# A blockwise triangular inverse: the unit X turned by three full-width transposes, and the level masks multiplied by GpSimd

### What does this kernel compute?

```python
def step(S, inp):
    r_t, w_t, k_t, v_t, kk_t, a_t = inp
    sa = jnp.einsum('bhvk,bhk->bhv', S, -kk_t)
    S = (S * w_t[:, :, None, :] + sa[..., None] * (kk_t * a_t)[:, :, None, :]
         + v_t[..., None] * k_t[:, :, None, :])
    return S, jnp.einsum('bhvk,bhk->bhv', S, r_t)
...
S, o = lax.scan(step, S0, xs)
```

### What was edited?

A full-width turn, another order, and masks on GpSimd.

The turn of X in each pass was 12 products of 64x64 with the identity; it becomes three transposes of 128x128. TensorE's round becomes four products, four turns, four additions. ScalarE copies the pass's results (768 columns before) in two instructions, of 640 and 128 columns. The multiplication by the next level's mask goes from VectorE to GpSimd, with a semaphore of its own (`inv_m`), on which the next masked product waits. X is stored with its pairs in their natural order.

```diff
-        inv_out = [at(o + 2 * CM * C, 2, CM * C) for o in INV_AT]
+        inv_out = [at(o + 2 * CM * C, 2, 5 * C) for o in INV_AT]
+        inv_last = [at(o + 2 * CM * C + 10 * C, 2 * C) for o in INV_AT]
...
+        MASK_STEPS = [(i, j, lev) for i, j, lev in ALL_STEPS if lev + 1 < (SAMPLE_LEVELS if j == SAMPLE else LEVELS)]
+        MASK_AT = {(j, lev + 1): n + 1 for n, (_, j, lev) in enumerate(MASK_STEPS)}
+
+        def parity(v):
+            return v.rearrange("p (m a) v -> p a m v", a=2)
...
+            passes = [0, 0]
+            for i, j, lev in ALL_STEPS:
+                passes[lev > 0] += 1
+                if lev + 1 == levels(j):
+                    continue
+                if lev:
+                    pool.wait_ge(inv_yt, passes[1])
+                else:
+                    pool.wait_ge(inv_lsb, passes[0])
+                a = CONSTS["level"][0] + (lev + 1) * C
+                nc.gpsimd.tensor_tensor(inv_level[i], inv_all[i], over(consts[:, a:a + C], CM), ALU.mult).then_inc(inv_m, 1)
...
-            def quads(i, q, swapped, term):
-
-                for m in range(CM // 2):
-                    for c in (2 * m, 2 * m + 1):
-                        c0 = (q * (CM // 2) + m) * C
-                        for r in range(2):
-                            o = r ^ (c % 2) if swapped else r
-                            last = mm(banks[hp(o), 2 * i + c % 2, c0:c0 + C], *term(c, r), start=True, stop=True)
-                return last
-
-            def y_of(i, c, r):
-                return inv_out[i][hp(r), c % 2, (c // 2) * C:(c // 2 + 1) * C]
-
-            def t_of(i, c, r):
-                return inv_out[i][hp(r), c % 2, (CM // 2 + c // 2) * C:(CM // 2 + c // 2 + 1) * C]
-
             def inverse_first(i, j):
                 if j in BEFORE:
                     pe.wait_ge(inv_x, STEP_AT[BEFORE[j], LEVELS - 1])
-                quads(i, 0, False, lambda c, r: (KK[hp(r), c, cols(j)], A[hp(r), c, cols(j)]))
-                quads(i, 1, False, lambda c, r: (A[hp(r), c, cols(j)], KK[hp(r), c, cols(j)])).then_inc(inv_l, 1)
-
-            def inverse_turn(i, j, lev):
+                for q, (lhs, rhs) in enumerate(((KK, A), (A, KK))):
+                    for c in range(CM):
+                        c0 = (q * (CM // 2) + c // 2) * C
+                        for r in range(2):
+                            last = mm(banks[hp(r), 2 * i + c % 2, c0:c0 + C], lhs[hp(r), c, cols(j)], rhs[hp(r), c, cols(j)], start=True, stop=True)
+                last.then_inc(inv_l, 1)
+
+            def inverse_product(i, j, lev):
                 pe.wait_ge(inv_x, STEP_AT[j, lev - 1])
-                quads(i, 0, True, lambda c, r: (inv_level[i][hp(r), slot_of(c), :], xt_all[j][hp(r), slot_of(c), :]))
-                quads(i, 1, True, lambda c, r: (xt_all[j][hp(r), slot_of(c), :], ident[hp(r), hp(r)])).then_inc(inv_yt, 1)
+                pe.wait_ge(inv_m, MASK_AT[j, lev])
+                for c in range(CM):
+                    for r in range(2):
+                        mm(banks[hp(c % 2), 2 * i + r, c // 2 * C:(c // 2 + 1) * C], inv_level[i][hp(r), c, :], xt_all[j][hp(r), c, :], start=True, stop=True)
+
+            def inverse_turn(i, j):
+                for m in range(CM // 2):
+                    c0 = (3 + 2 * (m // 2)) * C
+                    last = nc.tensor.transpose(banks[:, 2 * i + m % 2, c0:c0 + 2 * C], flat(xt_all[j][:, 2 * m:2 * m + 2, :]), ident)
+                last.then_inc(inv_yt, 1)
+
+            def turned_block(i, m):
+                return inv_last[i] if m == 2 else inv_out[i][:, m, 3 * C:5 * C]
 
             ny = [0]
 
             def inverse_add(i):
                 ny[0] += 1
                 pe.wait_ge(inv_ytsb, ny[0])
-                quads(i, 0, True, lambda c, r: (t_of(i, c, r), y_of(i, c, r))).then_inc(inv_d, 1)
+                for c in range(CM):
+                    for q in range(2):
+                        last = mm(banks[hp(q), 2 * i + c % 2, c // 2 * C:(c // 2 + 1) * C],
+                                  turned_block(i, c // 2)[hp(c % 2), q * C:(q + 1) * C],
+                                  inv_out[i][hp(c % 2), q, c // 2 * C:(c // 2 + 1) * C], start=True, stop=True)
+                last.then_inc(inv_d, 1)
 
             for steps in ROUNDS:
                 for i, j, lev in steps:
                     if lev:
-                        inverse_turn(i, j, lev)
+                        inverse_product(i, j, lev)
                     else:
                         inverse_first(i, j)
+                for i, j, lev in steps:
+                    if lev:
+                        inverse_turn(i, j)
                 for i, j, lev in steps:
                     if lev:
                         inverse_add(i)
...
-            inverse_turn(3, SAMPLE, 1)
+            inverse_product(3, SAMPLE, 1)
+            inverse_turn(3, SAMPLE)
             first_states((2, 3))
             inverse_add(3)
...
-                    f(inv_out[i], pair_of(i), ACT.Copy).then_inc(inv_ytsb, 1)
+                    f(inv_out[i], banks[:, 2 * i:2 * i + 2, 0:5 * C], ACT.Copy)
+                    f(inv_last[i], banks[:, 2 * i, 5 * C:7 * C], ACT.Copy).then_inc(inv_ytsb, 1)
                 else:
                     act.wait_ge(inv_l, steps_out[0])
-                    f(halves(flat(inv_all[i])), pair_of(i, 1), ACT.Copy).then_inc(inv_lsb, 1)
+                    f(parity(inv_all[i]), pair4(i, 0), ACT.Copy).then_inc(inv_lsb, 1)
...
-                    link(v.tensor_tensor(split(xt_all[j]), pair4(i, 1), masked(const("level0_t")), ALU.mult))
-                    v.tensor_tensor(xt_all[j], xt_all[j], over(const("ids"), CM), ALU.add)
-                    v.tensor_tensor(inv_level[i], inv_all[i], level(1), ALU.mult).then_inc(inv_x, 1)
+                    link(v.tensor_tensor(parity(xt_all[j]), pair4(i, 1), masked(const("level0_t")), ALU.mult))
+                    v.tensor_tensor(xt_all[j], xt_all[j], over(const("ids"), CM), ALU.add).then_inc(inv_x, 1)
                     return
                 count[1] += 1
-                if lev + 1 < levels(j):
-                    dve.wait_ge(inv_yt, count[1])
-                    v.tensor_tensor(inv_level[i], inv_all[i], level(lev + 1), ALU.mult)
                 dve.wait_ge(inv_d, count[1])
-                v.tensor_tensor(halves(flat(xt_all[j])), pair_of(i, 1), halves(flat(xt_all[j])), ALU.add).then_inc(inv_x, 1)
+                v.tensor_tensor(parity(xt_all[j]), pair4(i, 0), parity(xt_all[j]), ALU.add).then_inc(inv_x, 1)
 
             dve.wait_ge(factors_ready, 1)
             for steps in ROUNDS:
```

More of the change, by code:

```diff
@@ L291, in trunk @@
         BEFORE = {4: 0, 5: 1, 6: 2, 7: 3, SAMPLE: 7}
[L293 to L300, removed]
+        ALL_STEPS = [x for r in ROUNDS for x in r] + [(3, SAMPLE, lev) for lev in range(SAMPLE_LEVELS)]
+        MASK_STEPS = [(i, j, lev) for i, j, lev in ALL_STEPS if lev + 1 < (SAMPLE_LEVELS if j == SAMPLE else LEVELS)]
+        MASK_AT = {(j, lev + 1): n + 1 for n, (_, j, lev) in enumerate(MASK_STEPS)}
+        def parity(v):
+            return v.rearrange("p (m a) v -> p a m v", a=2)
         def pair4(i, q):
@@ L466, in trunk @@
         kk_scaled, kk_decayed, k_shrunk, shifted = [sem(n) for n in ("kk_scaled", "kk_decayed", "k_shrunk", "shifted")]
-        inv_l, inv_lsb, inv_yt, inv_ytsb, inv_d, inv_x = [sem(n) for n in (
-            "inv_l", "inv_lsb", "inv_yt", "inv_ytsb", "inv_d", "inv_x")]
+        inv_l, inv_lsb, inv_yt, inv_ytsb, inv_d, inv_x, inv_m = [sem(n) for n in (
+            "inv_l", "inv_lsb", "inv_yt", "inv_ytsb", "inv_d", "inv_x", "inv_m")]
         s0_in, s0_t, s0_ready = sem("s0_in"), sem("s0_t"), sem("s0_ready")
@@ L964, in _ @@
             first_states((4, 5))
-            inverse_turn(3, SAMPLE, 2)
+            inverse_product(3, SAMPLE, 2)
+            inverse_turn(3, SAMPLE)
             inverse_add(3)
@@ L1043, in _ @@
                     pe.wait_ge(o_sb, n)
-                pairs(7, lambda c, q: xt_all[j][hp(q), slot_of(c), :], lambda c, q: u_buf[hp(q), c, :]).then_inc(sa_psum, 1)
+                pairs(7, lambda c, q: xt_all[j][hp(q), c, :], lambda c, q: u_buf[hp(q), c, :]).then_inc(sa_psum, 1)
                 if n:
```

### What did one profiled run look like?

How to read it: one execution, slowest core, us unless ns; L and a number is a source line. 1 busy time by engine, 2 the same in 40 slices (tenths; PEclk the granted TensorE clock), 3 DMA queues, 4 the chain that set the end, 5 groups by cost and what they waited for, 6 DMA issues and landing times.

```text
span 1940.9 us, 39484 instructions
## 1 busy us (share of the span) xinstructions
PE 1750.7 (90%) x18224; PEld 1607.0 (83%) x18224; DVE 814.9 (42%) x1183; ACT 586.7 (30%) x943; POOL 22.4 (1%) x37
## 2 busy tenths in 40 slices
PE   7999986679879899999999799878878999999995
PEld 6677775659859799999999799756457999999994
DVE  4546235545552544224433566244125543144433
ACT  4324023313353411122212422345434212222122
POOL 0000000000000000000000000100000000000000
PEclk9999999979989899999999999979988999999998
DMA  8221130001043244464322421441922322432111
GB/s 290 80 65 66 41 99 5 4 15 45 5 165 130 69 158 137 161 205 157 115 88 85 143 92 44 144 131 43 251 96 73 88 74 61 115 89 81 51 55 49
DMA packets 208820, 187.52 MB, mean 97 GB/s; under 512 B 13976, under 2 KB 199448, under 8 KB 207504
## 3 DMA queue, kind: packets, MB, share of 16 engines
q1 hardware_dynamic: 205440, 170.74, 28.8%
q0 software_dynamic: 3216, 14.26, 2.1%
HBM read 170.72 MB, written 41.13 MB: 109 GB/s over the span
## 4 chain that ended last, share of the span: by engine, by line
PE 63%; ACT 4%; DVE 3%; issue 1%; POOL 0%; DVEq 0%; ACTq 0%; POOLq 0%
PE banks L759 51%; PE banks L1335 3%; PE banks L1095 2%; ACT arena L1629 2%; PE banks L724 1%; PE banks L1293 1%; PE banks L1202 1%; PE banks L1262 1%; PE banks L1220 1%; PE banks L1364 1%; DVE arena_r L2207 0%; DVE arena L2231 0%; ACT arena_r L1769 0%; DVE arena L2251 0%; PE banks L1161 0%
## 5 line engine op out<-in xcount | busy, mean ns | idle before, releaser
L759 PE MATMUL banks<-arena_r 128*128 128x288 f32 x7440 | 1001.9, 297 | 12.9 <-DVE arena_r L2220 12.9
L759 PEld LDWEIGHTS banks<-arena_r 128*128 128x128 f32 x7440 | 996.8, 189 | 14.9 <-issue 13.1
L2207 DVE TENSOR_TENSOR arena_r<-ring,arena_r 128x2048 fp32r<-128x2048 f32 (+2 forms) x84 | 166.7, 1987 | 214.4 <-ACT arena_r L1769 214.4
L710 PE MATMUL banks<-arena,ring 128*128 128x288 f32 (+2 forms) x808 | 200.5, 410 | 0.9 <-ACT mkt L1491 0.7
L1769 ACT ACTIVATE arena_r<-ring 128x2048 fp32r<-128x2048 f32 (+2 forms) x84 | 140.0, 1669 | 199.4 <-PE banks L759 199.3
L710 PEld LDWEIGHTS banks<-arena,ring 128*128 128x128 f32 (+2 forms) x808 | 151.2, 188 | 49.0 <-issue 1.0
L1095 PE MATMUL banks<-consts,arena 128*128 128x128 f32 (+3 forms) x548 | 82.3, 293 | 42.5 <-DVE arena L2254 12.9
L1095 PEld LDWEIGHTS banks<-consts,arena 128*128 128x128 f32 (+3 forms) x548 | 62.4, 151 | 64.5 <-DVE arena L2254 13.3
L1438 ACT ACTIVATE arena<-banks 128x576 f32<-128x576 f32 (+1 forms) x65 | 42.0, 648 | 227.3 <-PE banks L759 110.0
L2287 DVE TENSOR_TENSOR qmem<-banks,qmem 128x576 f32<-128x576 f32 x44 | 33.3, 758 | 168.2 <-PE banks L759 168.1
L1629 ACT ACTIVATE arena<-banks 128x512 f32<-128x512 f32 (+3 forms) x142 | 69.5, 525 | 94.4 <-PE banks L1095 61.5
(11 more groups left out here) (234 smaller groups left out, 1513.2 us busy)
## 6 DMA issues: line engine op xcount, KB each, us to landing
ring<-in_w_ffn_in SPq DMA_DIRECT2D x88, 512.0 KB, 5.1
ring<-in_w_ffn_out SPq DMA_DIRECT2D x32, 704.0 KB, 4.5
out<-in_cache_win_g SPq DMA_DIRECT2D x16, 1016.0 KB, 7.5
ring<-in_a_w_in SPq DMA_DIRECT2D x10, 1024.0 KB, 5.2
arena<-in_cache_win_g SPq DMA_DIRECT2D x80, 128.0 KB, 5.5
arena<-in_cache_mem SPq DMA_DIRECT2D x16, 512.0 KB, 5.0
arena<-in_cache_win_g SPq DMA_DIRECT2D x16, 512.0 KB, 4.7
out<-in_cache_win_g SPq DMA_DIRECT2D x8, 1008.0 KB, 7.6
```

Source lines behind the costliest of these rows:

```text
L710: last = mm(banks[0:m, s + a, 0:HALF], w[0:parts, k, c0:c0 + m], x[0:parts, k, a * HALF:(a + 1) * HALF], start=(k == 0), stop=(k == nk - 1))
L759: last = mm(banks[:, s + a, 0:HALF], w[i][:, k, c0:c0 + P], x[j][:, k, a * HALF:(a + 1) * HALF], start=(k == 0 and m == 0), stop=(k == nk ...
L2207: last = v.tensor_tensor(lo, ring[:, n % RING, 0:nk * w], hi.bitcast(F32), ALU.subtract)
```

### What were the times without the change?

| What | Value |
|---|---|
| profiled execution | 1942.72 us |
| span of its core | 1940.9 us |
| TensorE products busy, share of span | 90% |
| VectorE / ScalarE / GpSimd busy | 42% / 30% / 1% |
| mean granted TensorE clock, share of full speed | 0.963 |
| the inverse (first to last product of line 909) | 271.2 to 379.8 us |
| VectorE's addition to X (line 2004) | 42, mean 553 ns |
| ScalarE's copy of a level-0 matrix (128x384, line 1559) | 9, mean 491 ns |
| queue of instructions (page, part 3) | 143 packets, 2.34 MB |

### Did it help?

Change in run time: -0.94%.

The changed kernel takes 1919.64 us, median of 19 runs (1909.44 to 1940.03), against 1934.62 us (median of 19). The ratio is 0.9906, 95% interval 0.988 to 0.9931: some 18 us less by the ratio, 15.0 us by the medians. In the profiled executions the span goes from 1940.9 to 1921.5 us, 19.4 us less, and the inverse alone (first to last product) from 108.6 us to 88.5 us, 20.1 us less. Nothing outside the inverse is needed to account for the gain. The mean granted clock in the inverse was 0.97 before and 1.00 after; what this adds to the 20.1 us is not separated.

A forecast was written before the change was run, and what follows sets the result against it. The prediction took the inverse, some 109 of 1941 us, to be paced by its number of TensorE instructions: 20 us won by fewer records, some 6 us given back by the new chain, so about 14 us less: 1920 us, range 1904 to 1937.

The forecast's parts named there:

- 20 us won: In the inverse's 42 passes: 54 TensorE records each instead of 72, 756 fewer, 5.9 stretches at 3.45 us, so 20 us less.
- 6 us given back: In the inverse's rounds: all products precede the first turn, ScalarE's copies no longer overlap them; some 6 us lost.
- What set the pace: In the inverse: the number of TensorE instructions sets the pace, about 3.45 us for each 128 loads, not their size.
- The masks: In the inverse: VectorE's 18.1 us of masks leave an engine that wasn't the limit.
- The strongest way to the other side: GpSimd's four multiplies per round: at 2.9 us each, a round near 12 us against 7.8, the time about 1976 us.

### Why was the prediction right?

The main cause: the change takes 882 TensorE records out of a phase whose pace was set by the count of its records and not by TensorE's busy time, and the phase falls from 108.6 to 88.5 us; the span falls by 19.4 us. The prediction was 1920 us, 14 us less than before; measured were 1919.64 us, 15.0 us less by the medians and 18 us (13 to 23) by the ratio. The mechanism was right; that the time was met to 0.4 us is luck. The prediction's terms were 20 us won and 6 us given back. Measured, each on one trace, they are 23.8 us by the count of records and 1.4 us by the masks won, and 5.3 us given back: 19.9 us, beside the 20.1 us that the inverse lost. Two later series put the median of the kernel before at 1941.29 and 1938.54 us.

**What set the pace.** The prediction read from the trace that TensorE stopped for nothing the profile shows after each 128 weight loads, and that the next stretch began 3.45 us after the last. That held, and two kernels together show it, which added about the same busy time to TensorE but not the same number of records. With 882 small products' records put into the kernel before, TensorE was busy for 27.6 us more and the inverse grew by 24.9 us; 882 / 128 stretches of 3.45 us are 23.8 us. With 168 wide records it was busy for 31.0 us more, but the inverse grew by 4.2 us, and 168 / 128 stretches are 4.5 us; the stops fell from 34.9 to 7.6 us meanwhile. With the small records the stops ended 3.45 us apart while their lengths went from 0.81 to 1.49 us. The change itself says the same: 1008 records of the old turn at 15 ns (24 loads in 0.35 us) are 14.7 us of TensorE's time and 126 transposes at 107 ns are 13.5 us, so by TensorE's time alone the transposes would win about 1 us, and the inverse lost 20.1 us. Some stretches of the kernel before took up to 4.0 us, and why is open.

A load and its product are two instructions, so 128 pairs are 256. The Trainium skill, "Runtime: NRT & Kernel Launch", section "Instruction fetch mechanics", says that instructions come in blocks of 256 and 16 KiB, fetched while the current ones run. The traces agree with the size: the instruction queue moved 143 packets and 2.34 MB before, 16.4 KB each, 136 after, 150 with the 882 small records and 144 with the 168 wide ones. All of TensorE's loads and products, cut into blocks of 256, are 142.4, 135.5, 149.3 and 143.7 blocks in these four kernels, and the packets are the next whole number each time. The Trainium skill calls the cost of crossing such a block mostly hidden; if the fetch is the stop, it wasn't hidden here, with 34.9 us of stops in 108.6 us. That the fetch itself is the stop is inferred from these counts; no record shows it.

**How many records go.** The prediction took a transpose for two records, like each float32 product here, so 756 records and 20 us. This was its mis-sized term: 126 transposes made 126 records, so 882 records went, worth 23.8 us.

**What the new order gives back.** All four products come before the first turn, so ScalarE's copies start later and chain behind it; the prediction put some 6 us on that, and about 5.8 us on a round; a round without a long stop took 5.72 us. With the turn put back right behind each product the inverse took 83.2 us, so the order costs 5.3 us. In the changed kernel a round is bound by this chain: ScalarE is idle for 2.54 us in front of its first copy, and its four pairs of copies then pace the additions. The stops that are left come on top (a round with 1.29 us of them took 7.07 us). Of 25.4 us that the fewer records and the masks' move together saved (108.6 less 83.2), 20.1 us are left.

**The masks.** The prediction said that moving 18.1 us from VectorE would not matter, because VectorE wasn't the limit. Moved alone in the kernel before, the masks changed nothing in the time that can be measured (1.001, 0.9975 to 1.0046), though the inverse of that one trace was 5.0 us longer, at a lower granted clock (0.92 against 0.97). Put back on VectorE in the changed kernel they cost 1.4 us of inverse, in one trace of each.

**The strongest way to the other side** was a GpSimd multiplication of 2.9 us or more (called five times VectorE's 549 ns, which are 2.7 us; nothing hangs on the difference). It takes 1.00 us, below the 1.7 us up to which it was said to hide behind ScalarE, and four of them end 3.88 us after the first turn. On VectorE the same multiplication took 0.55 us, so GpSimd needs 1.8 times as long. The Trainium skill, "GPSIMD Engine Reference", section "Elementwise — side-by-side cycle accounting", gives 1.96 times for a wider float32 addition; the trace agrees in kind.

### What carries over to other kernels?

Where a stage is made of many tiny products, count TensorE's records between the stops: if the stops end a fixed time apart and their lengths vary, the stage is paid by instruction, and one full-width transpose (one record, where four float32 products of 64x64 were eight) is worth more than its time suggests. To test it, add the same busy time once in many records and once in few, and price what was added from its own rows: the length after one such run alone fitted both readings here. Work moved off an engine that nobody waits for buys nothing by itself. When the pace falls, look for the chain that comes out: here, with the records fewer, the order alone was worth 5.3 us.

### What did the runs show of the hardware that was not expected?

VectorE's addition of the identity, whose two inputs both lie in SBUF, took 558 ns before and 820 ns in the changed kernel, where GpSimd multiplies beside it; with the masks back on VectorE it took 559 ns, and with only the masks moved to GpSimd in the kernel before 821 ns. VectorE's addition that reads PSUM and SBUF took 553 and 556 ns. The addition of the identity runs 9 times, so this costs 2.4 us of VectorE's time. TensorE's masked products of the changed kernel waited 1.7 us for it (their row above).

Twelve transposes of 128x128 in float32 took 107 ns each back to back (weight loads of 1.29 us for 12), though the median record is 273 ns long.
